# The entry's four square-sum matmuls against one, with the quarters merged on VectorE

**Profile.** One profiled execution on the slowest core, in us unless ns is written; L12 is line 12 of the kernel. 1 busy time (PEld: TensorE's weight loads), 2 busy tenths in 40 slices (PEclk: granted clock), 3 DMA queues, 4 the chain that ended last, 5 costly groups with the idle time before them and its releaser, 6 DMA issues.

```text
span 2248.0 us, 34334 instructions
## 1 busy us (share of the span) xinstructions
PE 2229.4 (99%) x12802; PEld 1967.3 (88%) x12802; DVE 1846.6 (82%) x2873; ACT 1167.1 (52%) x1709; POOL 111.3 (5%) x211
## 2 busy tenths in 40 slices
PE   8999999999999999999999999999999999999998
PEld 7888889888888888888899899989988888888887
DVE  7887989889889898988889888998766666666666
ACT  6554665555445454454457568656644444434344
POOL 0000000000111111111010000000000000000000
PEclk9999999999999999999999999999999999999999
DMA  8556654568888888888875554556655555555553
GB/s 318 187 181 248 235 218 159 184 243 302 307 294 309 293 304 314 293 302 299 302 273 180 201 211 151 188 191 227 238 182 194 187 187 197 187 197 188 190 200 116
DMA packets 86883, 515.61 MB, mean 229 GB/s; under 512 B 9781, under 2 KB 10341, under 8 KB 37584
## 3 DMA queue, kind: packets, MB, share of 16 engines
q1 hardware_dynamic: 57168, 405.82, 49.7%
q0 software_dynamic: 28992, 106.43, 13.8%
q10 hardware_dynamic: 576, 1.31, 0.2%
HBM read 511.39 MB, written 2.14 MB: 228 GB/s over the span
## 4 chain that ended last, share of the span: by engine, by line
PE 96%; DVE 3%; ACT 1%; issue 0%; DMA 0%; SPq 0%; ACTq 0%; DVEq 0%
PE ps L584 24%; PE ps L598 12%; PE ps L658 10%; PE ps L906 8%; PE ps L908 8%; PE ps L907 8%; PE ps L663 5%; PE ps L655 3%; PE ps L654 3%; PE ps L656 3%; PE ps L692 1%; PE ps L690 1%; PE ps L691 1%; PE ps L735 1%; PE ps L745 1%; DVE wl L1667 1%
## 5 line engine op out<-in xcount | busy, mean ns | idle before, releaser
L1667 DVE TENSOR_TENSOR wl<-raw,wh 128x1024 fp32r<-128x1024 f32 x762 | 928.9, 1221 | 303.5 <-ACT wh L1105 301.1
L1105 ACT ACTIVATE wh<-raw 128x1024 fp32r<-128x1024 f32 x766 | 805.7, 1056 | 637.2 <-PE ps L908 310.2
L584 PE MATMUL ps<-xs,wh 128*128 128x512 f32 x1744 | 418.0, 391 | 0.0
L584 PEld LDWEIGHTS ps<-xs,wh 128*128 128x128 f32 x1744 | 320.5, 188 | 62.0
L1775 DVE CUSTOM_DVE_ANT_0 modraw<-modraw,cb 128x1024 f32<-128x1024 f32 x192 | 233.0, 1218 | 11.3 <-DMA modraw<-in_wmod 10.9
L598 PEld LDWEIGHTS ps<-xs,wl 128*128 128x128 f32 x1744 | 224.1, 191 | 8.8
L598 PE MATMUL ps<-xs,wl 128*128 128x256 f32 x1744 | 226.9, 283 | 0.0
L658 PE MATMUL ps<-xs,wh 128*128 128x512 f32 x880 | 223.5, 396 | 0.0
L658 PEld LDWEIGHTS ps<-xs,wh 128*128 128x128 f32 x880 | 158.3, 189 | 29.8 <-issue 0.6
L584 PE MATMUL ps<-xc,wh 128*128 128x512 f32 x608 | 150.2, 389 | 0.0
L534 POOL DMA_DIRECT2D modraw<-in_wmod x172 | 90.8, 528 | 1040.3 <-DVE modp L1775 1037.1
(11 more groups left out here) (368 smaller groups left out, 3548.5 us busy)
## 6 DMA issues: line engine op xcount, KB each, us to landing
raw<-in_w SPq DMA_DIRECT2D x381, 1024.0 KB, 5.1
modraw<-in_wmod POOLq DMA_DIRECT2D x192, 512.0 KB, 4.8
x<-in_x SPq DMA_DIRECT2D x4, 512.0 KB, 9.1
raw<-in_w SPq DMA_DIRECT2D x4, 512.0 KB, 8.9
tbias<-rel_rows POOLq DMA_DIRECT2D x4, 512.0 KB, 6.8
cb<-c_silu POOLq DMA_DIRECT2D x1, 1024.0 KB, 5.0
g2row<-g_rows POOLq DMA_DIRECT2D x1, 1024.0 KB, 10.5
finrow<-in_fin POOLq DMA_DIRECT2D x1, 1024.0 KB, 4.9
```

Source lines behind the costliest of these rows:

```text
L584: m = nc.tensor.matmul(PS[(b + bi) % 4][:, :], hi[:, t * P:(t + 1) * P], src[k].rearrange("p a t -> p (a t)"), start=opens and first and n ...
L1105: nc.scalar.activation(wh[:, h % HS, :], raw[:, u % RAW, (h % 2) * 1024:(h % 2 + 1) * 1024], ACT.Copy).then_inc(s_round, 1)
L1667: nc.vector.tensor_tensor(wl[:, h % HS, :], raw[:, (h // 2) % RAW, (h % 2) * 1024:(h % 2 + 1) * 1024], wh[:, h % HS, :].bitcast(F32), ALU. ...
```

**Old kernel.**

- time, median of 3: 2250.62 us (2249.77 to 2250.86)
- profiled execution, its own time: 2249.81 us
- its span: 2248.0 us
- PE busy: 2229.4 us (99%)
- DVE busy: 1846.6 us (82%)
- ACT busy: 1167.1 us (52%)
- chain that ended last, by engine: PE 96%, DVE 3%, ACT 1%
- idle of PE with a releaser in the list of waits: 9.9 us, ahead of its first matmul
- granted clock of PE, mean: 0.999

**Computes.**

```python
def rmsnorm(x, g):
    xf = x.astype(jnp.float32)
    y = xf * lax.rsqrt(jnp.mean(xf * xf, axis=-1, keepdims=True) + EPS)
    return (y * g.astype(jnp.float32)).astype(x.dtype)
...
    a = rmsnorm(h, attn_norm[i])
    proj = a @ w_in[i]
```

**Patch.** For the first norm each quarter is no longer brought down to one block and summed by PE. Quarters 1 to 3 are added on to the running sum of the quarters before (a 128x512 addition in `sq` each), as the later norms of the kernel already do; after quarter 3 one addition makes a single 128x256 block, and one square sum on PE follows, ahead of half 7. ACT squares quarter g (2 and 3) when the merge of quarter g-1 has been made, in place of the reduction of quarter g-2.

```diff
-        FIRST_BLOCKS, ENTRY_SUMS = 4, {5: (0, 1), 6: (2,), 7: (3,)}
+        FIRST_BLOCKS, ENTRY_SUM = 4, 7
...
-        SUMS = lambda n: n + 3 if n else 0
-        summed_to = lambda n, i=0: sqs[:, n % 2, :] if n else sqs[:, i, :]
-        MERGES = lambda n: 3 * (n - 1) if n else 0
+        SUMS = lambda n: n
+        summed_to = lambda n: sqs[:, n % 2, :]
+        MERGES = lambda n: 3 * n
...
-            def square_sums(n, i=0):
-
-                pe.wait_ge(s_sqs, SUMS(n) + i + 1)
-                nc.tensor.matmul(PS[4][:, 0:T], ones[:, :], summed_to(n, i), start=i == 0, stop=i == (0 if n else 3)).then_inc(s_ssq, 1)
+            def square_sums(n):
+
+                pe.wait_ge(s_sqs, SUMS(n) + 1)
+                nc.tensor.matmul(PS[4][:, 0:T], ones[:, :], summed_to(n), start=True, stop=True).then_inc(s_ssq, 1)
...
-                    for g in ENTRY_SUMS.get(h, ()):
-                        square_sums(N_ATTN, g)
+                    if h == ENTRY_SUM:
+                        square_sums(N_ATTN)
...
-                if n == 0 and g >= 2:
-                    act.wait_ge(s_sqs, g - 1)
-                elif g >= 2:
+                if g >= 2:
                     act.wait_ge(s_sqr, MERGES(n) + g - 1)
...
-                if n and g:
+                if g:
                     nc.vector.tensor_tensor(pair, pair, other, ALU.add).then_inc(s_sqr, 1)
                     dve.wait_ge(s_sqr, MERGES(n) + g)
-                if not n or g == 3:
-                    if n:
-                        dve.wait_ge(s_ssq, max(4, SUMS(n - 1)))
-                    nc.vector.tensor_tensor(summed_to(n, g), pair[:, 0, :], pair[:, 1, :], ALU.add).then_inc(s_sqs, 1)
+                if g == 3:
+                    if n >= 2:
+                        dve.wait_ge(s_ssq, SUMS(n - 1))
+                    nc.vector.tensor_tensor(summed_to(n), pair[:, 0, :], pair[:, 1, :], ALU.add).then_inc(s_sqs, 1)
```

**After the run.** About level: a run takes 0.21% more time than it did.

| | before | changed |
|---|---|---|
| time, median of 16 | 2250.39 us (2249.58 to 2250.92) | 2255.02 us (2254.51 to 2256.19) |
| ratio | | 1.0021, interval 1.0014 to 1.0028 |
| profiled execution, its own time / its span | 2249.81 / 2248.0 us | 2256.19 / 2254.4 us |
| PE busy | 2229.4 us | 2231.9 us |
| DVE busy | 1846.6 us | 1847.5 us |

The kernel became 4.6 us slower. The busy times hardly tell it: DVE has 0.9 us more, and PE has 2.5 us more although six of its matmul records are gone. The list of waits of the changed kernel does (who waited, for whom: us in all, times, longest); before the change PE waited for ACT's `wh` ahead of its first matmul (9.9 us), for `prob` (0.5) and for `xd` (0.2). The last two stand unchanged in both kernels; the 9.9 us of the page before leaves them out.

The account below looks back on a forecast made before the run. PE, 99% busy, was taken to set the time. Despite 1.3 us of sums saved, the serial loop and bank 0 move half 8 from 35.66 to near 39.8 us, +4.1 us never regained: 2254.7 us, range 2253.4 to 2256.3.

Parts of the forecast that it names:

- PE sets the time, and nothing later gives an idle stretch back: Whole kernel: PE is 99% busy, so whatever holds it in the entry stays in the total.
- PE has no waits there: After the entry: PE's only listed idle time is 9.9 us ahead of its first matmul, so nothing later recovers a delay.
- Three sums of 0.43 us leave PE, 0.8 us of work comes on DVE, harmless alone: First norm: PE -1.3 us; on DVE three 0.42 us reductions go, three 0.68 us merges come; the added DVE work alone harmless.
- The other outcome that the prediction named, 2249.3 us with the three sums saved: Entry: rounding and subtractions have more lead than reckoned, the gap closes, saved sums stay saved; faster by over 0.2%: 0.02.
- The loop runs twice: Entry, quarters 2 and 3: square 1.06, rounding 1.04, subtraction 1.22, two additions 1.36 us in series; ends 35.7 instead of 30.4.
- 0.9 us of waiting ahead of half 6, about 3.6 us ahead of the sum: PE in the entry: waits 0.9 us for half 6's low part, reaches last sum near 32.1 us, idles about 3.6.
- Half 8 waits for bank 0, until near 39.8 us, +4.1 us in all: After half 7: DVE takes bank 0 5 us later than at 34.32, so half 8 starts near 39.8, not 35.66.
- Should the clock fall, another microsecond on top: PE's idle gap ahead of the last sum: a clock fall there would add another microsecond, outside the +4.1 us.
- within 0.2%: Whole kernel: chance 0.58 that the time stays within 0.2% of before.
- slower: Whole kernel: chance 0.40 that it becomes slower by over 0.2%.

**Why the prediction was right.**

The main cause of the 4.6 us, 3.6 of them, is one wait: in the changed kernel ACT may square quarter 2 only when quarter 1 has been merged, and quarter 3 only when quarter 2 has. That put squaring, rounding, subtracting and adding in series for two turns and delayed half 7 of the weights (ACT rounds each half, DVE subtracts it for its low part, PE needs both) and the squares alike. With this wait moved alone, in the kernel before, without merges and with all four sums, the time rose by 3.6 us (2253.82 against 2250.26). With the merges and the single sum kept and a third buffer in place of the wait for quarter 1's merge, the rise was gone (2250.17 us).

- *PE sets the time, and nothing later gives an idle stretch back.* Right: from half 8 to the last matmul both kernels took 2204.1 to 2204.2 us. That PE has no waits there was misread: both traces have 0.5 us for `prob` and 0.2 us for `xd`. They were the same in both.
- *Three sums of 0.43 us leave PE, 0.8 us of work comes on DVE, harmless alone.* Right: with the third buffer the time was that of the kernel before. The other outcome that the prediction named, 2249.3 us with the three sums saved, did not come even then. DVE, with its added work, emptied bank 0 (the result bank that half 8 writes next) 0.44 us later, PE waited 0.62 us for it, and what was left of its lead, 0.35 us, went at 91.6 us in a wait for DVE's `sec`.
- *The loop runs twice, about 4.7 us a turn and 0.2 more in the first for a small exponential, and the last reduction ends near 35.7 us.* Right: the square of quarter 2 began at 26.04 us, that of quarter 3 at 30.93, 4.9 us later, the second turn took 4.7 us more, and the last reduction ended at 36.05 us. The Trainium skill (TensorE: Matmul & The Clock Gate, the table at its head) calls the queues of ScalarE and VectorE strictly in order. The trace agrees: in the kernel before the rounding of half 6 ran at 24.81 us, here it came at 27.20 us, behind the square that had waited 2.69 us and the small exponential.
- *0.9 us of waiting ahead of half 6, about 3.6 us ahead of the sum.* Ahead of half 6 it was 0.4, 0.4 and 1.0 us in three traces, less where PE itself had started slower. Ahead of the sum the three traces show 3.3 to 3.4 us.
- *Half 8 waits for bank 0, until near 39.8 us, +4.1 us in all.* Right in mechanism, hidden in the traces of the changed kernel: DVE took bank 0 from 39.67 us, but PE was still in half 7. With the idle stretch filled by spare matmuls the wait appeared, 0.60 us, and half 8 began at 40.08 us; that kernel was 3.8 us over the kernel before (2254.42 against 2250.59).
- *Should the clock fall, another microsecond on top.* It was left out of the sum as a side case, and it happened in all three traces of the changed kernel. In the first trace, the slowest of the sixteen executions, it cost 2 us at half 8 (42.16 against 40.1 with the gap filled), of which some 0.3 us came back later, since the kernel with the filled gap waited 0.36 us for `sec` and the changed one did not; in the medians it cost 0.57 us (2254.99 against 2254.42).

So the mechanism was right, but that 2254.7 came within 0.3 us of the 2255.02 measured is in part luck: what the sum held, 4.1 us, was 3.8 us when the clock stayed up, and the 0.6 us of the clock was missing from it. The chances of "within 0.2%" and "slower", 0.58 and 0.40, should have stood nearly even: the median lies at 0.21%, with an interval on both sides of 0.2%.

What stays open is how the rest divides. The changed kernel was 4.6, 5.0 and 4.4 us over the kernel before in its three comparisons. Less 3.6 for the wait and 0.6 for the clock, 0.2 to 0.9 us are left. The traces point to the merges, each 0.27 us longer than a reduction, and to the last quarter, which has a reduction of 0.42 us behind its merge: counted from PE's first matmul, half 8 began after 29.5 us with the wait moved alone, and after 30.1 us with wait, merges and a filled gap. No run tried this apart.

**What to carry to other kernels.**

In an engine's fixed order a wait delays all that stands behind it, so before a release is moved from one instruction to a later one, look at what stands behind the waiting instruction and whether that feeds the releasing engine: here ACT and DVE fed each other, and a release moved by one quarter put two turns of 4.9 and 4.7 us in series ahead of PE. A buffer more cost no time and took the whole loss away. Where PE has no slack afterwards, price an idle stretch of some 3 us with the slower matmuls behind it, and ask of work taken off PE whether the next bank is free earlier too: here 1.3 us of matmuls less gained 0.1 us, within the noise.

**What the runs showed of the hardware.**

- PE's granted clock fell from 2.4 to 1.2 GHz in all three traces with an idle stretch of 3.3 to 3.4 us. It fell about 2.5, 2.2 and 4.1 us after PE's last matmul had ended, in the third case 0.7 us after PE had started again, and stayed low for 6.8, 6.8 and 3.4 us of work and waiting. It did not fall where, after the start, the longest idle stretch was 1.1 us, or where the gap had been filled and 0.54, 0.35 and 0.60 us of idle were left. The Trainium skill (TensorE: Matmul & The Clock Gate, What's actually happening) says that the monitor behind the clock gate follows how busy PE has been and runs freely, not in step with the kernel's start; the traces agree, since the same kernel saw the fall at three different moments, twice within the gap and once just behind it.
- At 1.2 GHz the pairs of a 512- and a 256-column matmul followed each other every 0.64 us, at 2.4 GHz every 0.35 us.
- A plain fp32 matmul is two records: 0.43 us of PE's stream for 256 columns and 0.86 us for 512, at 2.4 GHz (the 14 records of seven matmuls began over 2.8 and over 5.6 us, 32.4 to 35.2 and 32.7 to 38.3). I had reckoned the wider one at 0.43, as if its price did not grow with the columns.
